# Mixer A of a gated encoder block: 11 of 16 key tiles summed on VectorE, value sums multiplied straight from PSUM, eight probability buffers, query and gate halves alternating

**Trace summary.** How to read it: one execution, slowest core, us unless ns; L and a number is a source line. 1 busy time by engine, 2 the same in 40 slices (tenths; PEclk the granted TensorE clock), 3 DMA queues, 4 the chain that set the end, 5 groups by cost and what they waited for, 6 DMA issues and landing times.

```text
span 1202.9 us, 17462 instructions; the slowest of 8 cores (1195.1 to 1202.9 us)
## 1 busy us (share of the span) xinstructions
PE 1144.4 (95%) x5876; PEld 547.7 (46%) x5876; DVE 606.4 (50%) x910; ACT 512.1 (43%) x903; POOL 79.2 (7%) x163
## 2 busy tenths in 40 slices
PE   2788999999999999999999999999999999999996
PEld 0444644444444554454454455444444444444443
DVE  1578568878786663655555556512122121212255
ACT  4453587878787643543444444321111111111132
POOL 0000100000000000000000000001111111120000
PEclk8888999999999999999999999999999999999999
DMA  8972432222132423332332430046566654539534
GB/s 247 278 212 44 77 64 36 36 36 35 23 67 36 88 43 55 62 53 42 64 54 36 71 53 14 1 66 113 85 114 102 111 80 66 79 75 247 146 127 153
DMA packets 30038, 102.15 MB, mean 85 GB/s; under 512 B 3456, under 2 KB 7552, under 8 KB 26880
## 3 DMA queue, kind: packets, MB, share of 16 engines
q0 software_dynamic: 20304, 63.27, 31.8%
q1 hardware_dynamic: 9648, 37.78, 9.8%
HBM read 155.90 MB, written 8.39 MB: 137 GB/s over the span
## 4 chain that ended last, share of the span: by engine, by line
PE 90%; DVE 4%; DMA 3%; ACT 2%; issue 1%; SPq 0%; ACTq 0%; DVEq 0%; POOLq 0%
PE pb L218 90%; DVE s_arena L218 2%; DMA s_gain<-xt 1%; DMA s_wsl<-w_in 1%; DVE s_hT L218 1%; ACT s_arena L218 1%; DMA s_yaT<-xt 1%; DVE s_gain L218 0%; ACT s_wsl L218 0%; ACT s_rs L218 0%; DVE s_yaT L218 0%; SPq L218 0%; ACT s_gain L218 0%; ACT s_stat L218 0%; DVEq L216 0%
## 5 line engine op out<-in xcount | busy, mean ns | idle before, releaser
L218 PE MATMUL pb<-s_hT,s_wsl 128*128 128x512 bf16 (+1 forms) x3456 | 754.0, 372 | 7.8 <-DMA s_wsl<-w_in 7.5
L218 PEld LDWEIGHTS pb<-s_hT,s_wsl 128*128 128x128 bf16 x3456 | 330.7, 99 | 383.1 <-issue 23.4
L218 ACT ACTIVATE s_arena<-pb 128x512 bf16<-128x512 f32 (+6 forms) x515 | 287.0, 577 | 283.2 <-PE pb L218 226.8
L218 DVE TENSOR_TENSOR s_arena<-pb,s_arena 128x512 f32<-128x512 f32 x96 | 77.9, 812 | 273.5 <-PE pb L218 271.4
L218 PE MATMUL pb<-s_arena 128*128 128x512 bf16 (+3 forms) x747 | 154.7, 311 | 7.7 <-DVE s_arena L218 6.7
L218 ACT ACTIVATE s_arena<-pb,s_mb 128x512 f32<-128x512 f32 x64 | 44.0, 687 | 249.9 <-PE pb L218 249.8
L218 DVE TENSOR_TENSOR s_arena<-s_arena 64x512 bf16<-64x512 f32 (+2 forms) x144 | 111.5, 774 | 19.6 <-ACT s_arena L218 13.3
L218 POOL DMA_DIRECT2D s_wsl<-w_in x92 | 48.7, 531 | 914.2 <-PE pb L218 833.6
L218 PEld LDWEIGHTS pb<-s_arena 128*128 128x128 bf16 x747 | 62.8, 98 | 67.8 <-issue 14.7
L218 DVE TENSOR_TENSOR s_arena<-s_arena,s_rope 128x512 f32<-128x512 f32 (+3 forms) x136 | 89.9, 661 | 4.3 <-DVE s_arena L218 0.7
L218 DVE TENSOR_TENSOR s_gain<-s_gain,s_arena 128x512 f32<-128x512 f32 (+1 forms) x90 | 62.2, 691 | 22.8 <-ACT s_arena L218 15.2
(11 more groups left out here) (72 smaller groups left out, 599.5 us busy)
## 6 DMA issues: line engine op xcount, KB each, us to landing
s_wsl<-w_in POOLq DMA_DIRECT2D x92, 512.0 KB, 5.3
y<-s_arena SPq DMA_DIRECT2D x14, 512.0 KB, 3.4
s_yaT<-xt SPq DMA_DIRECT2D x6, 1024.0 KB, 9.1
s_arena<-xt SPq DMA_DIRECT2D x4, 1024.0 KB, 13.0
s_wsl<-wba POOLq DMA_DIRECT2D x16, 256.0 KB, 3.8
s_hT<-xr SPq DMA_DIRECT2D x4, 1024.0 KB, 16.5
s_hT<-wout POOLq DMA_DIRECT2D x8, 512.0 KB, 33.6
s_ybT<-xt SPq DMA_DIRECT2D x2, 1024.0 KB, 16.0
```

Source lines behind the costliest of these rows:

```text
L218: ins = getattr(engine, fn[0])(**fn[1])
```

**Timings so far.**

- median of 3 runs: 1202.65 us (1200.76 to 1204.57)
- profiled execution: 1204.74 us, span 1202.9 us (slowest of 8 cores: 1195.1 to 1202.9 us)
- PE busy (matmul): 1144.4 us, 95%
- DVE busy: 606.4 us, 50%
- ACT busy: 512.1 us, 43%
- chain that ended last: PE 90%, DVE 4%, DMA 3%, ACT 2%
- q0 (weights): 63.27 MB, 31.8% of 16 engines

**Reference program.**

```python
h = rms_norm(x, norm_gain)
qa, ka, va, ga, qb, kb, vb, gb, za, zb = split(h @ w_in)        # 11776 columns
# mixer A: 8 query heads on 2 key/value heads, head size 128, 2048 keys, bidirectional
qa = axial_rotary(rms_norm(qa, q_norm_gain)); ka = axial_rotary(rms_norm(ka, k_norm_gain))
p  = softmax(qa @ ka.T * 128 ** -0.5)                           # dense, over all keys
ya = (p @ va) * silu(ga)
# mixer B: dilated windows, three groups of 4 heads, gated by silu(gb)  -> yb
merged = sigmoid(za + b0) * (ya @ w_branch_a) + sigmoid(zb + b1) * (yb @ w_branch_b)
y = rms_norm(x + merged @ w_out, final_norm_gain)
```

**Modification.** In mixer A, key tile 6 joins the ten tiles summed on VectorE, so that five tiles of a group (3, 7, 11, 14, 15) keep a ones matmul. The probability buffers become eight; the two new ones lie in parts of `gain` that were free. The epilogue no longer copies bank 6 to SBUF ahead of the division: it multiplies bank 6 by the reciprocal directly, and frees the bank only then. Its two ones matmuls are offered in two steps and the first signals too. From head 2 on, the weights of a head's query and gate projections are taken together, and the four halves go query 0, gate 0, query 1, gate 1 in place of both query halves and then both gate halves. Mixer B, which shares the buffer list `pbufs`, takes its buffers from the same pool, now eight.

```diff
-                          ... ("pb", list(range(6))), ...
+                          ... ("pb", list(range(8))), ...
...
-                [gain[:, 256 * i:256 * (i + 1)].bitcast(BF16) for i in range(2)]
+                [gain[:, 256 * i:256 * (i + 1)].bitcast(BF16) for i in range(4)]
...
-        DSET = (0, 1, 2, 4, 5, 8, 9, 10, 12, 13)
+        DSET = (0, 1, 2, 4, 5, 6, 8, 9, 10, 12, 13)
...
         def projA():
             yield from ge("sc", 10)
-            for nm, h in [("qa", 0), ("qa", 1), ("ga", 0), ("ga", 1)] + [(nm, h) for h in range(2, 8) for nm in ("qa", "ga")]:
+            def one(nm, h, w, sl):
+                b = yield from X.alloc("pj", 1)
+                yield from mm16(w, sl * 512, 512, b, 0.25)
+                if nm == "qa":
+                    fork(rope_post(...), 0.3, "qpost")
+                else:
+                    fork(silu_post(...), 0.1, "silu")
+                yield
+            for nm, h in [("qa", 0), ("qa", 1), ("ga", 0), ("ga", 1)]:
...
                 for sl in range(2):
-                    b = yield from X.alloc("pj", 1)
-                    yield from mm16(w, sl * 512, 512, b, 0.25)
...
+                    yield from one(nm, h, w, sl)
+            for h in range(2, 8):
+                wq = getw(("qa", h), 7)
+                yield
+                wg = getw(("ga", h), 6)
+                yield
+                for nm, w, sl in (("qa", wq, 0), ("ga", wg, 0), ("qa", wq, 1), ("ga", wg, 1)):
+                    yield from one(nm, h, w, sl)
...
                     def epi(h=h, qb=qb):
                         yield from X.alloc("ep")
-                        CP(tmp, pb[6][:], [PS(6)], ["tmp"])
-                        X.free("Oa", 6)
-                        yield
                         yield from ge(("hl", h, qb), 1)
-                        MM(pb[7][:], ones_bf, hiP, False, False, ["ones", "hiP"], [PS(7)], inc=False)
+                        MM(pb[7][:], ones_bf, hiP, False, False, ["ones", "hiP"], [PS(7)], inc=True)
+                        yield
                         MM(pb[7][:], ones_bf, loP, False, True, ["ones", "loP"], [PS(7)])
...
-                        TT(tmp, tmp, rec, ALU.mult, ["tmp", "rec"], ["tmp"])
+                        TT(tmp, pb[6][:], rec, ALU.mult, [PS(6), "rec"], ["tmp"])
+                        X.free("Oa", 6)
                         yield
```

More of the change, by code:

```diff
@@ L538, in build_nc @@
         for nm, items in (("pj", [0, 1, 2, 6, 7]), ("S", [3, 4, 5]), ("sq", [0, 1]), ("std", [0, 1]), ("qn", [0]),
-                          ("t1", [0]), ("t2", [0]), ("pb", list(range(6))), ("ep", [0]), ("Oa", [6]), ("La", [7]), ("acc", [0]), ("swp", [0, 1]), ("bt1", [0, 1]),
+                          ("t1", [0]), ("t2", [0]), ("pb", list(range(8))), ("ep", [0]), ("Oa", [6]), ("La", [7]), ("acc", [0]), ("swp", [0, 1]), ("bt1", [0, 1]),
                           ("bt2", [0, 1]), ("O", [])):
@@ L749, in projA @@
             yield from ge("sc", 10)
-            for nm, h in [("qa", 0), ("qa", 1), ("ga", 0), ("ga", 1)] + [(nm, h) for h in range(2, 8) for nm in ("qa", "ga")]:
+            def one(nm, h, w, sl):
+                b = yield from X.alloc("pj", 1)
+                yield from mm16(w, sl * 512, 512, b, 0.25)
+                if nm == "qa":
+                    fork(rope_post(b, sl * 512, 0, qaTs[h % 2][:, sl * 512:(sl + 1) * 512], ("qaT", h % 2, sl),
+                                   lambda h=h: X.get("S_done") >= h - 1, partial(q_done, h, sl)), 0.3, "qpost")
+                else:
+                    fork(silu_post(b, sgas[h % 2][:, sl * 512:(sl + 1) * 512], ("sga", h % 2, sl),
+                                   lambda h=h: X.get("E_done") >= 2 * (h - 1), partial(X.setf, ("sg", h, sl))), 0.1, "silu")
+                yield
+            for nm, h in [("qa", 0), ("qa", 1), ("ga", 0), ("ga", 1)]:
                 if (nm, h) == ("ga", 0):
@@ L755, in projA @@
                         S.alias(("sga", a_ // 2, a_ % 2), ["xb5"])
-                w = getw((nm, h), 0 if (nm, h) in (("qa", 0), ("qa", 1)) else 7)
+                w = getw((nm, h), 0 if nm == "qa" else 7)
                 yield
                 for sl in range(2):
-                    b = yield from X.alloc("pj", 1)
-                    yield from mm16(w, sl * 512, 512, b, 0.25)
[L761 to L766, removed]
-                    yield
+                    yield from one(nm, h, w, sl)
[6 more added lines that the diff above has]
+                    yield from one(nm, h, w, sl)
         def q_done(h, sl):
@@ L779, in attA_S @@
                 S.alias(("pbuf", i), ["xb4"])
-            for k_ in [("pbuf", i) for i in range(4, 6)] + ["acc", "hiP", "loP"]:
+            for k_ in [("pbuf", i) for i in range(4, 8)] + ["acc", "hiP", "loP"]:
                 S.alias(k_, ["gain"])
@@ L865, in epi @@
                         yield from X.alloc("ep")
-                        CP(tmp, pb[6][:], [PS(6)], ["tmp"])
-                        X.free("Oa", 6)
+                        yield from ge(("hl", h, qb), 1)
+                        MM(pb[7][:], ones_bf, hiP, False, False, ["ones", "hiP"], [PS(7)], inc=True)
                         yield
-                        yield from ge(("hl", h, qb), 1)
-                        MM(pb[7][:], ones_bf, hiP, False, False, ["ones", "hiP"], [PS(7)], inc=False)
                         MM(pb[7][:], ones_bf, loP, False, True, ["ones", "loP"], [PS(7)])
@@ L1286, in gain_load @@
             yield from ge("E_done", 16)
-            S.alias("gain", [("pbuf", i) for i in range(4, 6)] + ["acc", "hiP", "loP"])
+            S.alias("gain", [("pbuf", i) for i in range(4, 8)] + ["acc", "hiP", "loP"])
             S.dma("sp", gain[:], gf_d, "c_gain", writes=["gain"])
```

**Outcome.** Change in run time: -0.57%.

The changed kernel took 1195.71 us (median of 5 runs, 1194.98 to 1197.29), the kernel before 1202.89 us beside it (1200.76 to 1204.57): ratio 0.9943, 95% interval 0.9928 to 0.9957. That is 7.2 us less, where 4.0 were forecast.

What follows compares the result with a forecast made beforehand. The prediction took mixer A to be bound by TensorE's own issue. It summed 1202.65 - 3.4 (ones matmuls) - 1 (idle time) + 0.4 (held bank 6) = 1198.6 us, with a range of 1193 to 1204 us.

Steps and rivals of the forecast that it cites:

- TensorE's issue as the bound: Mixer A, 200 to 250 us: TensorE starts 232 matmuls, one per 0.2155 us, with no idle time and clock at 1.00.
- The removed ones matmuls: Mixer A: one ones matmul fewer on TensorE in each of 16 groups, 16 x 0.2155 = 3.4 us saved.
- VectorE's trade of a copy for an add: Each mixer A group: VectorE drops one copy of 0.69 us for one more add of 0.69 us, the same sum.
- Idle time given back: TensorE in mixer A: four windows hold 3.1 us idle, of which 1 us was counted as won.
- The alternating halves and the two buffers as the only things that give it back: Mixer A: these two parts can only give back TensorE's idle time, counted as 1 us.
- Bank 6 held until the division is done: Mixer A epilogue: next value products start some 7 us later, about 36 matmuls fill that, hidden nearly whole; +0.4 us.
- The strongest rival: Mixer A: first value matmul 0.6 us late in 16 groups, 9.6 us lost against 4.4 won, 1207.9 us; slower: chance 0.14.

**Why the prediction was right, and which of its steps was not.**

**The main cause.** TensorE bounds the stretch from mixer A's first epilogue to the merge of the two mixers. On a core with an undisturbed clock it went from 634.8 to 626.2 us. Two things make the 8.6 us. Sixteen ones matmuls are gone, with two more matmuls at the edges 3.9 us of issue at 0.2155 each. And 4.7 us of stalls of TensorE are gone, nearly all of them in mixer A, where 6.5 us of stalls became 1.9. They have no single owner: all engines run in one fixed order, each part of the change moves that order, and only together do they make one with few stalls in mixer A. What each kernel took on a core whose clock did not fall, in us:

| kernel | mixer A, first to last epilogue | last epilogue to the merge | both |
|---|---|---|---|
| before | 250.9 | 383.9 | 634.8 |
| changed | 243.1 | 383.1 | 626.2 |
| changed, halves in their old order | 245.2 | 380.8 | 626.0 |
| changed, six buffers | 253.5 | 380.9 | 634.4 |
| changed, bank copied and the two ones matmuls in one step | 250.9 | 383.9 | 634.8 |
| changed, bank copied, ones matmuls in two steps | 244.0 | 381.7 | 625.7 |
| changed, ten tiles | 252.5 | 381.1 | 633.6 |
| before, with the eleventh tile | 249.4 | 381.7 | 631.1 |
| before, with the halves alternating | 249.3 | 381.8 | 631.1 |

In mixer A undoing a part costs time, from 1 or 2 us (the copy put back: 244.0 to 245.1 us on its eight cores) to 10.4 (six buffers). Only the one step for the two ones matmuls, without the copy, leaves the order of all engines and mixer A's time as they were, as far as its falls of the clock let one tell. Behind it a second thing is at work: shortly before the merge TensorE waits 1.1 + 0.8 + 0.3 us for VectorE in some orders and 0.3 us in the others, and that is the 2.2 us between the two levels of the second column. The changed kernel keeps this pause.

The kernel's median moved by 7.2 us, to 1195.71, and not by 8.6. The clock has a part in that which is not measured out. A fall to 0.50 costs 1.6 to 1.7 us; the slowest core of the changed kernel lost 3.3 us so, but the slowest of the kernel before lost 3.4. Six cores of eight have a fall in the stretch, for two before, and the middle core went from 1197.5 to 1191.9 us only.

**TensorE's issue as the bound, one matmul per 0.2155 us: right.** The changed kernel issues 233 or 234 in each 50 us from 200 to 350 us, and has no idle time. By the Trainium skill, "TensorE: Matmul & The Clock Gate", section "Wait — 56ns, not 53.3ns?", warm matmuls of 512 columns start 215.7 ns apart; the trace agrees.

**The removed ones matmuls, 3.4 us: right for the changed kernel, by count.** It has 16 matmuls fewer, and no idle time beside them from 200 to 350 us. It is not a price that holds in any order. With the eleventh tile as the only change on the kernel before, the total fits (3.7 us of the stretch, 4.4 us between the medians, 1198.48 for 1202.88), but by luck: mixer A, which lost the matmuls, won only 1.5 us, and 2.2 came from the pause before the merge.

**VectorE's trade of a copy for an add is no cost: right, and more than that.** With only the sixteen copies put back VectorE was busy 9.5 us longer and the kernel took 1192.39 us, no slower than the changed one. VectorE had room for both.

**Idle time given back, 1 us: wrong.** This is the step that failed: the term was mis-sized, 4.7 us against 1, and with it the 4.0 us of the whole sum, where the stretch won 8.6. The forecast added up the idle time that the windows show (3.1 us in four of them) and took a third. But between the first and the last epilogue the profile shows 3.7 us of idle time before, and counting the matmuls finds 6.5: one matmul is drawn 0.379 us long and the next can start 0.2155 us after it, so a stall below 0.16 us is not seen, and of a longer one 0.16 us is not. And stalls went not by a share but nearly all, to 1.9 us.

**The alternating halves and the two buffers as the only things that give it back: incomplete.** In the changed kernel the alternation is worth 2.1 us of mixer A and brings a pause of the same size before the merge, so that the stretch without it took 626.0 us for 626.2. Alone on the kernel before it takes 3.7 us off. The buffers are needed: with six the stretch took 634.4 us. But so is a part that the forecast did not count here, the ones matmuls in two steps: beside the copy, in one step 634.8 us, in two 625.7.

**Bank 6 held until the division is done, +0.4 us: nearly nothing, as forecast, by a shorter wait.** The forecast had the next value products 7 us later, to be filled with about 36 matmuls. It took the 7 us from an add to the running sum at 227.81; the division of that epilogue began at 228.42. And it counted from the copy, which there began 3.9 us before the ones matmuls. In an epilogue of the changed kernel the division began 4.4 us after the first of the matmuls by ones that follow the last value product, and the next value products went 5.4 us after that last one. 24 matmuls, five scores and sixteen projections among them, filled the time without a gap. There was more to fill it with than the 36: 514 projections in fifteen groups of the kernel before are 34 for each, with eight scores 42. The copy that frees the bank early, put back, changed the stretch by 0.5 us (625.7 for 626.2). But the fill needs the two more buffers: with six the stretch took 634.4 us.

**The strongest rival, each group's first value product 0.6 us late, 9.6 us lost in 16 groups (1207.9 us): did not come.** Something of its size came with six buffers, 8.2 us of stalls, which ate the gain and no more (1202.51 us).

**The clock was not in the sum.** That a change of order can change how many cores fall, two of eight before and six after, was not thought of. How much of the 1.4 us between 8.6 and 7.2 is its work stays open. The range of 1193 to 1204 us held 1195.71, and would have held 1194.3, a gain of the full 8.6 us: it was wide enough for a gain of twice the forecast, and the agreement in the number says little for the sum behind it.

**What to carry to other kernels.**

Count a bound engine's instructions between two landmarks and take off their issue time: that finds stalls that busy shares hide (here 6.5 us, where 3.7 were shown). Where a generator lays down one fixed order for all engines, removing work moves the order too, and stalls must be measured for the combination: two ones matmuls offered in two steps and not in one were worth 9.1 us beside the old copy and made no difference to the order without it, and the same alternation of halves 3.7 us in one kernel and nothing over the same stretch in the other. Measure in parts, too: an effect of 2 us in mixer A was cancelled, and one of 1.5 us made to look like the 3.7 expected, by a pause 366 us further on that no one had changed. Before you keep all parts of such a change, try it with each one undone: two of the kernels made that way were 3 to 4 us faster than the whole change, if their times (1191.29 and 1192.39 us), taken beside runs of the same kernel before (1202.59 and 1202.88 us), are set against 1195.71. Both lack the pause before the merge.

**What the runs showed of the hardware that was not expected.**

- The granted clock fell to 0.50 only behind short pauses of TensorE. In the profiles of all eleven kernels its falls to 0.50 within the stretch stand at four places, each at the end of such a pause or right behind it. One of these pauses, 1.1 + 0.8 + 0.3 us with a few matmuls between, some 369 us behind mixer A's last epilogue, exists in four of the kernels: before, changed, changed with the whole old epilogue, and changed with the two ones matmuls in one step. There 13 of the 28 cores whose stretches are used fell behind it. In the other seven kernels, where 0.3 us of the pause are left, none of 48 did. Two of the chips had kernels of both kinds, and on both it was so. A single fall costs 1.6 to 1.7 us (384.7 or 384.8 in place of 383.1 us).
- How often a core falls behind a pause is open. The changed kernel had falls in the stretch on six cores, the same kernel with the halves in their old order on one (median 1191.29 us, not 1195.71); but the other pauses, which both have, are followed by falls more often in the changed kernel too. As the medians were not taken on one chip, the share of the falls in that difference is not settled.
- Windows with the same pause of TensorE, about 2 us, are followed by a fall on one core (0.83, 51 matmuls in 10 us) and not on another (1.00, 59 matmuls).
- A float32 multiply on VectorE costs the same with one operand in PSUM as with both in SBUF, 690 and 685 ns for 128x512.
